# Expert weights of a mixture-of-experts layer: the low halves of all pieces subtracted on VectorE instead of two thirds on VectorE and one third on GpSimd

**Trace summary.** The page is one execution under the profiler, slowest core; times in us unless marked ns, Lnnn a source line. Parts: engine busy times, 40 slices in busy tenths (PEclk is TensorE's granted clock), DMA queues, the critical chain, the costliest instruction groups (busy, mean ns, idle before and its releaser), DMA issues. The chain is left out here.

```text
span 2908.9 us, 38971 instructions
## 1 busy us (share of the span) xinstructions
PE 2497.8 (86%) x11726; PEld 1895.2 (65%) x11727; DVE 1701.6 (58%) x1602; ACT 1246.9 (43%) x1792; POOL 820.5 (28%) x512
## 2 busy tenths in 40 slices
PE   4969989989899889999998899398999899998850
PEld 2747547456466478787786788386777677776640
DVE  5744755746646654544443444666677856778828
ACT  3523754645646633332322222154454543455515
POOL 1000101001000043435351100055455544655533
PEclk7989999999899999999999999599999999999985
DMA  7334113022030165555553443287578865768789
GB/s 254 133 109 109 35 43 92 26 63 66 19 91 23 34 195 177 154 179 158 180 159 124 161 158 130 82 318 260 198 283 331 282 238 216 283 272 314 277 299 386
DMA packets 232927, 502.38 MB, mean 173 GB/s; under 512 B 20098, under 2 KB 136834, under 8 KB 208131
## 3 DMA queue, kind: packets, MB, share of 16 engines
q1 hardware_dynamic: 190244, 364.34, 36.7%
q0 software_dynamic: 28384, 103.82, 10.3%
q10 hardware_dynamic: 14208, 33.04, 2.9%
HBM read 416.74 MB, written 84.41 MB: 172 GB/s over the span
## 5 line engine op out<-in xcount | busy, mean ns | idle before, releaser
L1655 DVE TENSOR_TENSOR moe_low<-moe_raw,moe_high 128x2048 fp32r<-128x2048 f32 x128 | 451.5, 3546 | 92.6 <-ACT moe_high L1768 92.6
L1655 POOL TENSOR_TENSOR moe_low<-moe_raw,moe_high 128x2048 fp32r<-128x2048 f32 x64 | 313.1, 4892 | 418.5 <-ACT moe_high L1768 417.9
L1768 ACT CAST moe_high<-moe_raw 128x2048 fp32r<-128x2048 f32 x192 | 355.2, 1910 | 38.1 <-issue 33.3
L862 DVE TENSOR_TENSOR_SCAN att_prod<-att_stay,att_prod,all_causal 128x512 f32<-128x512 f32 x192 | 241.4, 1311 | 45.2 <-ACT att_stay L760 45.1
L672 PEld LDWEIGHTS att_turned<-all_ident,att_prod 128*128 128x128 f32 x1088 | 123.2, 148 | 160.7 <-DVE att_prod L862 127.2
L963 PE MATMUL mix_gate_ps<-mix_hT_high,mix_wg_high 128*128 128x512 f32 x512 | 201.8, 394 | 27.2 <-DVE mix_hT_low L1073 17.5
L805 DVE TENSOR_TENSOR att_piece_low<-att_x,att_piece_high 128x512 fp32r<-128x512 f32 x128 | 88.4, 692 | 226.2 <-ACT att_piece_high L724 225.5
L1702 PE MATMUL moe_down<-moe_high,moe_act_hT_high 128*128 128x512 f32 x352 | 153.2, 435 | 67.7 <-issue 63.9
L1800 ACT CAST moe_act_hT_high<-moe_turned 128x512 fp32r<-128x512 f32 x44 | 25.8, 587 | 431.9 <-DVE moe_y L1861 229.2
L672 PE MATMUL att_turned<-all_ident,att_prod 128*128 128x128 f32 x1088 | 170.4, 295 | 43.4 <-DVE att_prod L862 39.9
L769 ACT COPY att_prodT<-att_turned 128x512 f32<-128x512 f32 (+3 forms) x320 | 156.0, 531 | 111.5 <-PE att_turned L672 110.6
(11 more groups left out here) (287 smaller groups left out, 5750.1 us busy)
## 6 DMA issues: line engine op xcount, KB each, us to landing
moe_raw<-in_w_exp_gate SPq DMA_DIRECT2D x64, 1024.0 KB, 7.9
moe_raw<-in_w_exp_up SPq DMA_DIRECT2D x64, 1024.0 KB, 8.7
moe_raw<-in_w_exp_down SPq DMA_DIRECT2D x64, 1024.0 KB, 5.6
att_x<-hT_rows SPq DMA_DIRECT2D x128, 256.0 KB, 3.2
mix_raw_g<-in_w_in SPq DMA_DIRECT2D x64, 512.0 KB, 4.0
y_rows<-moe_y ACTq DMA_DIRECT2D x44, 512.0 KB, 8.0
mix_raw_mod<-in_w_ada POOLq DMA_DIRECT2D x32, 512.0 KB, 5.3
y_rows<-moe_zero SPq DMA_DIRECT2D x21, 512.0 KB
```

Source lines behind the costliest of these rows:

```text
L862: dve.tensor_tensor_scan(prod[:, n % PROD_RING, h, 0:m * P], stay[:, n % 2, h, 0:m * P], mask, start, ALU.mult, ALU.max).then_inc(prod_don ...
L1655: eng.tensor_tensor(low[:, c], raw[:, c], high[:, c].bitcast(F32), ALU.subtract).then_inc(low_done[c], 1)
L1768: act.copy(high[:, c], raw[:, c]).then_inc(high_done[c], 1)
```

**Starting point.**

| what | value |
|---|---|
| time, median of 3 runs | 2913.51 us (2908.12 to 2915.43) |
| the profiled execution's own time | 2910.83 us |
| its span | 2908.9 us |
| mean granted TensorE clock | 0.926 |
| TensorE busy, whole span | 2497.8 us (86%) |
| VectorE busy | 1701.6 us (58%) |
| ScalarE busy | 1246.9 us (43%) |
| GpSimd busy | 820.5 us (28%) |
| low halves on VectorE | 128, mean 3546 ns |
| low halves on GpSimd | 64, mean 4892 ns |
| high halves on ScalarE | 192, mean 1910 ns |
| TensorE busy from 1900 to 2800 us, nine stretches of 100 us | 92.3, 94.5, 90.2, 88.5, 90.4, 96.5, 97.5, 85.4, 82.2 us |

**Task.**

```python
def hierarchical_moe(h, w_rg, b_rg, w_re, b_re, w_gate, w_up, w_down):
    t = h.reshape(n, d)
    ...
    combine = p_group[:, None] * jax.nn.softmax(top_val, axis=-1)
    expert_id = gsel * EXPERTS_PER_GROUP + top_idx
    ...
    xs = t[slot_tok].reshape(n_blocks, MOE_BLOCK, d)

    def expert_block(args):
        xb, e = args
        return (jax.nn.silu(xb @ w_gate[e]) * (xb @ w_up[e])) @ w_down[e]

    ys = lax.map(expert_block, (xs, block_e)).reshape(n_slots, d)
    out = jnp.zeros((n, d), t.dtype).at[slot_tok].add(ys * slot_w[:, None].astype(t.dtype))
    return out.reshape(b, s, d)
```

**Modification.** GpSimd no longer makes any low half; it only gathers rows. VectorE makes the low halves of both down pieces and of both up pieces, one after the other, at the places where it made one of them. The buffers, the loads, the casts and the products stay as they are.

```diff
--- before.py
+++ after.py
@@ -1565,7 +1565,6 @@
     HALF = KD * F // 2
     PIECES = 6
     GATE, UP, DOWN = (0, 1), (2, 3), (4, 5)
-    ON_POOL = (3, 5)
     with ExitStack() as stack:
         s = Scope(nc, stack, "moe")
         raw = s.sb("raw", [P, PIECES, HALF])
@@ -1665,25 +1664,13 @@
                 pool.nop(nofuse=True)
                 pool.indirect_dma_start(h[u][:], None, h2_dram, bass.IndirectOffsetOnAxis(ap=row[u][:], axis=0)).then_inc(h_loaded[u], 16)
 
-            def split_down(n):
-                with pool.If(is_new(pool, n)):
-                    split_low(pool, DOWN[1], ordinal(pool, n))
-
             def work(n, u, i, first, last):
-                if not first:
-                    split_down(n - 1)
                 if not last:
                     gather(n + 2, u, i + 1)
-                    with pool.If(is_new(pool, n + 1)):
-                        split_low(pool, UP[1], ordinal(pool, n + 1))
-
-            for c in ON_POOL:
-                pool.sem_inc(low_done[c], 1)
+
             gather(0, 0, 0)
             gather(1, 1, 0)
-            split_low(pool, UP[1], 1)
             more = all_blocks(pool, work)
-            split_down(2 * more + 1)
 
             pool.wait_ge(h_loaded[0], 16 * more + 32)
             pool.nop(nofuse=True)
@@ -1835,7 +1822,9 @@
         def _(dve):
             def split_down(n):
                 with dve.If(is_new(dve, n)):
-                    split_low(dve, DOWN[0], ordinal(dve, n))
+                    o = ordinal(dve, n)
+                    for c in DOWN:
+                        split_low(dve, c, o)
 
             def split_piece(n, pieces):
                 with dve.If(is_new(dve, n)):
@@ -1876,12 +1865,12 @@
                     dve.wait_ge(turn2_done, n)
                 dve.tensor_tensor(act_h[:], gated[:], up[:], ALU.mult).then_inc(act_done, 1)
                 if not last:
-                    split_piece(n + 1, UP[:1])
+                    split_piece(n + 1, UP)
                 if not first:
                     take(n - 1, 1 - u, i - 1 + u)
 
             dve.memset(zero[:], 0.0).then_inc(zero_set, 1)
-            for c in GATE + UP[:1] + DOWN[:1]:
+            for c in GATE + UP + DOWN:
                 dve.sem_inc(low_done[c], 1)
             dve.sem_inc(hT_low, 1)
             dve.sem_inc(gated_done, 1)
@@ -1889,7 +1878,7 @@
             dve.sem_inc(act_hT_low, 1)
             dve.sem_inc(y_done, 1)
             copy_hT(0, 0)
-            for c in GATE + UP[:1]:
+            for c in GATE + UP:
                 split_low(dve, c, 1)
             more = all_blocks(dve, work)
             copy_act_hT(2 * more + 1)
```

**Estimate beforehand.** VectorE was to bound new blocks at 20.1 us, with a DMA floor near; 32 at 20 us and 12 at 18.5 make 862 against 905, 43 us saved, plus a few from the clock: 2865 us, range 2830 to 2893.

**Effect.** New time over old: 0.9775, so faster.

| | before | after |
|---|---|---|
| time, median of 4 runs | 2911.92 us | 2846.42 us (2842.91 to 2849.42) |
| ratio, 95% interval | | 0.9775 (0.9759 to 0.9790) |
| span of the profiled execution | 2908.9 us | 2845.7 us |
| low halves on VectorE, count and busy | 128, 451.5 us | 192, 431.0 us |
| low halves on GpSimd, count and busy | 64, 313.1 us | none |

The change made the kernel 65.5 us faster. The stage is 71.1 us shorter; in the profiled executions it begins 4.3 us later and the final norm takes 3.6 us longer, which leaves the 63.2 us by which the spans differ. Of the 71.1 us, 47.8 are idle time of TensorE, and 23.3 are busy time: the same matmuls ran at a higher granted clock.

The account below looks back on a forecast made before the run.

Parts of the forecast that it names:

- Main cause: Expert stage: VectorE and GpSimd do not subtract side by side; 2.29 us alone became 7.12 beside a GpSimd one of 4.61.
- A third of the pieces moved over at no cost to VectorE: VectorE's low halves: 188 pieces at 2.29 us keep it busy 430 us instead of 445.
- Up pair 4.6 us instead of 7.1, ScalarE's down casts 2.5 us sooner: Up pieces on VectorE: a pair ends after 4.6 us, `y` follows, and ScalarE starts down casts 2.5 us sooner.
- Second down piece done another 2.6 us sooner: Second down piece, moved to VectorE: 2.29 us against 4.87 on GpSimd, less its queueing, saves another 2.6 us.
- VectorE as the next bound at 20.1 us a block: Blocks with a new expert: VectorE needs 18.2 us plus 1.9 waiting for ScalarE, 20.1, against TensorE's 18.4.
- The sum: Expert stage: 32 new blocks at 20 us and 12 others at 18.5 make 862 us instead of 905, 43 saved.
- The gather as a small side effect: GpSimd, free of splits, gathers up to a block earlier, removing waits like 1.82 us ahead of the transposes.
- The granted clock: TensorE in the expert stage: the granted clock of 0.93 rises when gaps close, saving a few us more.
- The DMA as a floor near the new pace: Expert stage loading: a DMA share of 0.90 puts a floor near as high as VectorE's 20.1 us a block.
- The way to slower: Six VectorE pieces delay `act_h` and `hT`'s low half in every new block, some 22 us each: about 2935 us; chance 0.06.

**Why the prediction was right in its direction and range, and too small in its gain.**

The prediction was 2865 us, in a range of 2830 to 2893; the kernel took 2846.4 us, against 2911.9 before. The forecast gain was 48.5 us, the measured one 65.5.

**Main cause.** The prediction held that VectorE and GpSimd do not run these subtractions at the same time, and that is so. While one ran on GpSimd, VectorE's low half waited, and behind it came `y`, ScalarE's casts and the next down product. That ring of VectorE and ScalarE, and not TensorE, sets the pace of blocks in a run of new experts. The number that shows the hindrance: with all low halves on VectorE, and 32 subtractions on a spare tile added on GpSimd that nobody waits for, the kernel took 2931.5 us instead of 2846.4, and VectorE's time with low halves rose from 431 to 528 us. With all of GpSimd's subtractions gone, the ring fell from 23.84 to 20.72 us. With the gather already early, taking both pieces from GpSimd gave 37.4 us of the 65.5 (2883.8 to 2846.4). Not all of that is hindrance: the down piece also took 4.9 us on GpSimd, right ahead of its product, where VectorE takes 2.3. The Trainium skill, "SBUF — State Buffer", section "SBUF: two separate sides", states that a VectorE operation with two inputs in SBUF and a GpSimd operation that reads SBUF need one port pair in common, which one instruction holds to its end while the other engine is fully blocked. The traces agree: a VectorE piece of 2.28 us took 7.12 us beside a GpSimd one of 4.61, and ended 2.16 us behind it.

**A third of the pieces moved over at no cost to VectorE: right.** The prediction put VectorE at 430 us with 2.29 us a piece; it was 431.0 us at 2.285. The length of what moved (64 pieces, 313 us on GpSimd) says nothing of its cost on VectorE; what counts is what VectorE had been losing to them.

**Up pair 4.6 us instead of 7.1, ScalarE's down casts 2.5 us sooner: right.** The pair took 4.49 us, and `y` followed the start of the up pieces after 4.40 us instead of 7.04, 2.64 us sooner. From one block to the next the parts of the ring, start to start, changed so:

| from, to | before | after |
|---|---|---|
| gate pair, `act_h` | 6.03 | 4.41 |
| up pieces, `y` | 7.04 | 4.40 |
| down pieces, `gated` | 2.30 | 4.41 |
| `gated`, next gate pair, over the low half of `hT` | 2.70 | 1.74 |
| all others | 5.77 | 5.76 |

The second down piece, which the ring has more of now, costs 2.1 us; the gate and up pieces gave 4.3 back, since either had stood behind a subtraction of GpSimd, and the gaps behind ScalarE closed.

**Second down piece done another 2.6 us sooner: right in kind, 2.2 us in the trace.** Counted from the start of VectorE's first down piece, the second was ready after 6.72 us on GpSimd (2625.39 to 2632.11) and is ready after 4.49 us on VectorE (2624.69 to 2629.18). The down product starts 0.1 us later in both kernels:

```profile
2627.24 4.87 POOL L1655 TENSOR_TENSOR moe_low<-moe_raw,moe_high 128x2048 fp32r<-128x2048 f32 x1 [9.10 <-ACT moe_high L1768]
```
```profile
2632.21 0.77 PE L1702 MATMUL moe_down<-moe_high,moe_act_hT_high 128*128 128x512 f32 x1 [3.31 <-issue]
```
```profile
2629.28 0.47 PE L1689 MATMUL moe_down<-moe_high,moe_act_hT_high 128*128 128x512 f32 x1 [1.18 <-issue]
```

(the first two rows before, the last one after.)

**VectorE as the next bound at 20.1 us a block: right in kind, 1 us low.** It named 18.2 us of work and 1.9 us of waiting for ScalarE. There are two such waits, 1.24 or 1.67 us ahead of the low half of `act_hT` and 2.0 ahead of the first down piece, so the steps in runs of new experts took 21.2 us. This error made the forecast of these blocks too fast.

**The sum: the step that failed.** It gave all 32 blocks with a new expert one price, 20 us, and the 12 others 18.5, 862 us in all. In the trace there are two kinds of new blocks. Fifteen that stand in runs are paced by the ring, 24.1 us before and 21.2 after. The 16 others went from 19.4 to 18.3 us, well under the 20 that the sum charged them, and the 12 without a new expert to 17.9. TensorE paces most of these: in the kernel after it was busy all of the 100 us from 2350 to 2450, where only every second block brings a new expert, so that a new one finds slack saved up in the block before:

```profile
2350.00:2450.00 100.00, 100.00 (x463) 82.05 (x461) 62.62 (x44) 43.53 (x33) 11.93 (x10) 1.00 0.55 205
```

Over 43 steps this makes 825.6 us, where the prediction's prices make 842 (31 at 20 and 12 at 18.5). A mean over blocks hid that the bound that it rightly found holds in only a third of them.

The sum's other side was low as well. It took 905 us for the 44 blocks before; the 43 measured steps took 894.8, 20.8 each, which makes 916 for 44. By the same working the blocks after make 845 and not 862. So the gain by blocks is 71 us and not 43, and of the difference 11 us lay in the figure for before and 17 in the prices for after. (The few us that the prediction added for the clock are part of the 71.)

**The gather as a small side effect: wrong.** The prediction counted the wait for rows, 1.8 us in the block shown. Moving the gather ahead of GpSimd's down piece, and nothing else, took the kernel from 2914.7 to 2883.8 us, 31 us (28 against the 2911.9 of the other comparison), some two fifths of the whole. It did two things: the waits for rows fell from 25.1 to 7.3 us, and GpSimd's up piece, which had stood in line behind the gather, began and so ended sooner, so that VectorE's took 6.07 us instead of 7.12. The late gather alone, put back with all low halves on VectorE, cost 9 us (2855.6 against 2846.4), though TensorE then waited 33.5 us for rows, more than the 25.1 of the kernel before. So most of the 31 us probably came from what the gather did to the subtractions; that share was argued from these two runs and not measured by itself.

**The granted clock: right, and larger than "a few".** TensorE was busy 23.3 us less with the same 3688 instructions. After a gap of 3.31 us ahead of a down product the granted clock was 0.51, which is the level of 1.2 GHz, and its matmuls took 0.63 us instead of 0.39; after the shorter gap of 1.18 us, as they are now, it stayed at 1.00. Windows view, before and then after, each of a down product behind its gap:

```profile
2632.20:2638.00 5.80, 5.79 (x14) 4.61 (x15) 5.80 (x4) 3.56 (x2) 5.00 (x3) 0.51 0.91 321
```
```profile
2629.30:2635.00 5.70, 5.70 (x24) 4.39 (x24) 5.70 (x4) 5.70 (x4) 0.00 (x0) 1.00 0.95 331
```

In about the same time 14 matmuls ran in the one and 24 in the other.

**The DMA as a floor near the new pace: not seen.** The share rose to 0.94 in the stretch from 2600 to 2700 us, and yet ScalarE waited for expert weights only 3.7 us inside the stage. VectorE's ring was longer.

**The way to slower** was VectorE late with `act_h` and the low half of `hT` in every new block. It is there, as 15 waits of TensorE for `act_h`, 10.8 us together, at most 0.9 us each: too little to matter.

**What to carry to other kernels.**

Before work is shared between VectorE and GpSimd, look whether an operation on one stretches where the other is at work: here a minimum of 2.28 us beside a mean of 3.58 told more than the engines' busy shares, and with a third of the pieces on GpSimd VectorE was busy longer with its two thirds (451.5 us) than it is with all of them (431.0). Find the ring that paces each kind of block and price the kinds apart, since a mean over blocks mixes those that a bound holds with those that it does not. Look also at what stands in line ahead of a critical instruction on an in-order engine: putting a gather of 2.2 us and its row copy ahead of it gained some 30 us, nearly as much as then taking the third of the pieces off GpSimd (37 us).

**What the runs showed of the hardware that was not expected.**

- The hindrance goes both ways, and not every VectorE operation takes part in it. Here VectorE's subtraction was first: it took its own 2.28 us, and GpSimd's, recorded while it ran, took 5.76 us instead of 4.6 and ended 4.48 us behind it. `y`, which reads one operand from PSUM, took its usual 1.23 us in the middle of GpSimd's and did not lengthen it:

```profile
1939.06 2.28 DVE L1655 TENSOR_TENSOR moe_low<-moe_raw,moe_high 128x2048 fp32r<-128x2048 f32 x1
1941.86 1.23 DVE L1861 TENSOR_TENSOR moe_y<-moe_down,all_gate 128x1024 f32<-128x1024 f32 x1 [0.51 <-PE moe_down L1704]
```
```profile
1940.06 5.76 POOL L1655 TENSOR_TENSOR moe_low<-moe_raw,moe_high 128x2048 fp32r<-128x2048 f32 x1 [10.35 <-ACT moe_high L1768]
```

- The recorded starts do not tell which one waits. In the kernel before, 31 up pieces of the two engines met. In the 25 in which VectorE's is recorded 0.35 us ahead of GpSimd's, VectorE's waited (7.12 us); in the 6 in which it is recorded 0.46 us or more ahead, GpSimd's did (5.76 to 6.30 us).

- Small work of GpSimd is held up too: its copy of 128 row numbers, 0.18 us with VectorE idle or on its PSUM operations, took about 2.25 us beside VectorE subtractions, and the mean of these copies fell from 1918 to 425 ns with the change.
- On GpSimd a 128x2048 subtraction took 4.6 to 5.0 us from two tiles to a third in 58 of 64 cases, and 3.60 us in the shortest cases seen on one tile in place, in plain float32.
